# Moving the sample-state update to GpSimd and reordering folds and norm sums in a hybrid decoder layer

## What was changed

Three things change. The decay of the samples' state and the final addition go from VectorE to GpSimd, between its second and third `low_attention`; the kv multiply stays on VectorE but goes ahead of the softmax maximum. On TensorE the head sums of group 2 go between the halves of unit 6, and three norm sums each go one unit ahead. On VectorE `border_low(0)` goes ahead of copy 15, and the second fold goes behind the split of weight 19. The loads, the stores and ScalarE's stream are not touched.

```diff
--- before.py
+++ after.py
@@ -772,10 +772,11 @@
             nc.tensor.transpose(PS[0:W, 4, 0:WINDOW], sT[:], ident[:])\
                 .then_inc(S["sT_turned"], 1)
             out_part(5, 1)
-            out_units(6, 7)
+            out_part(6, 0)
             pe.wait_ge(S["hqs_done"], 1)
             pe.wait_ge(S["s_exp"], 2)
             head_sums(2, 0, TPH, 4)
+            out_part(6, 1)
             out_part(7, 0)
             pe.wait_ge(S["s_prob"], 1)
             nc.tensor.transpose(PS[:, 3, 0:W], p_s[0:W, :], ident[0:W, 0:W]).then_inc(S["sP_turned"], 1)
@@ -783,14 +784,14 @@
             out_part(8, 0)
             sample_attend()
             out_part(8, 1)
-            out_units(9, 13)
+            out_units(9, 12)
             pe.wait_ge(S["s_attc_done"], 1)
             norm_sum(("F", 1, 0))
-            out_units(13, 19)
+            out_units(12, 18)
             norm_sum(("F", 1, 1))
-            out_units(19, 20)
+            out_units(18, 19)
             norm_sum(("S", 2, 0))
-            out_units(20, OUT_TILES)
+            out_units(19, OUT_TILES)
 
             def last_sum(part):
 
@@ -882,6 +883,13 @@
 
             low_attention(0)
             low_attention(1)
+            pool.wait_ge(S["s_o_done"], 1)
+            nc.gpsimd.tensor_tensor(state_s[:].rearrange("p t b v -> p (t b) v"), state_s[:].rearrange("p t b v -> p (t b) v"),
+                                    f_s[:].rearrange("p t b -> p (t b)").unsqueeze(2).broadcast_to([P, TPH * N_SAMPLE, HEAD]),
+                                    ALU.mult).then_inc(S["sdec_done"], 1)
+            pool.wait_ge(S["kv_done"], 1)
+            pool.wait_ge(S["sdec_done"], 1)
+            nc.gpsimd.tensor_tensor(state_s[:], state_s[:], kv_s[:], ALU.add).then_inc(S["snew_done"], 1)
             low_attention(2)
             pool.wait_ge(S["x_new"], 2 * NG)
             nc.gpsimd.memset(y[:], 0.0).then_inc(S["y_zero"], 1)
@@ -1841,15 +1849,16 @@
             small = lambda bank: PS[:, bank, 0:TPH * N_SAMPLE].rearrange("p (t b) -> p t b", t=TPH)
             seq(nc.vector.tensor_tensor(qk_s[:], hi_s[:], small(7), ALU.mult))
             nc.vector.tensor_tensor(HQ[:, :, ST], qk_s[:], small(6), ALU.add).then_inc(S["hqs_done"], 1)
-            per_head = lambda ap: ap[:].rearrange("p t b v -> p (t b) v")
-            factor = lambda ap: ap[:].rearrange("p t b -> p (t b)").unsqueeze(2).broadcast_to([P, TPH * N_SAMPLE, HEAD])
-            nc.vector.tensor_tensor(per_head(state_s), per_head(state_s), factor(f_s), ALU.mult).then_inc(S["sdec_done"], 1)
             dve.wait_ge(S["s_scored"], 1)
             for n in range(2):
                 turn = nc.vector.tensor_copy(sT[:, 32 * n:32 * n + 32], PS[:, 4 + n, 0:32])
             turn.then_inc(S["sT_done"], 1)
             out_evac(4)
             out_split(7)
+            dve.wait_ge(S["hv_in"], 32)
+            nc.vector.tensor_tensor(kv_s[:].rearrange("p t b v -> p (t b) v"), kv_s[:].rearrange("p t b v -> p (t b) v"),
+                                    kg_s[:].rearrange("p t b -> p (t b)").unsqueeze(2).broadcast_to([P, TPH * N_SAMPLE, HEAD]),
+                                    ALU.mult).then_inc(S["kv_done"], 1)
             dve.wait_ge(S["sT_turned"], 1)
             sink = vecs[0:64, V_SINKP:V_SINKP + 1]
             seq(nc.vector.tensor_reduce(st_s[0:64, 0:1], PS[0:64, 4, 0:WINDOW], AX_X, ALU.max))
@@ -1857,17 +1866,12 @@
             seq(nc.vector.tensor_scalar(st_s[0:64, 2:3], st_s[0:64, 1:2], -1.0, None, ALU.mult))
             nc.vector.tensor_tensor(st_s[0:64, 3:4], sink, st_s[0:64, 1:2], ALU.subtract).then_inc(S["s_max"], 1)
             out_evac(5)
-            dve.wait_ge(S["hv_in"], 32)
-            nc.vector.tensor_tensor(per_head(kv_s), per_head(kv_s), factor(kg_s), ALU.mult).then_inc(S["kv_done"], 1)
             out_split(8)
             dve.wait_ge(S["s_exp"], 2)
             seq(nc.vector.tensor_tensor(st_s[0:64, 4:5], st_s[0:64, 4:5], st_s[0:64, 3:4], ALU.add))
             seq(nc.vector.reciprocal(st_s[0:64, 5:6], st_s[0:64, 4:5]))
             nc.vector.tensor_scalar(p_s[0:64], p_s[0:64], st_s[0:64, 5:6], None, ALU.mult).then_inc(S["s_prob"], 1)
             out_evac(6)
-            dve.wait_ge(S["sdec_done"], 1)
-            dve.wait_ge(S["kv_done"], 1)
-            nc.vector.tensor_tensor(state_s[:], state_s[:], kv_s[:], ALU.add).then_inc(S["snew_done"], 1)
             out_split(9)
             head_scaled(2)
             out_evac(7)
@@ -1891,12 +1895,12 @@
             out_split(16)
             out_evac(14)
             out_split(17)
+            border_low(0)
             out_evac(15)
-            border_low(0)
             out_split(18)
             out_evac(16)
+            out_split(19)
             fold(("F", 1, 1))
-            out_split(19)
             out_evac(17)
             out_split(20)
             border_fold(0)
```

## The program it belongs to

```python
def hgrn2_chunk(S, q, k, logf, v):
    ...
    S_new = jnp.exp(GC)[..., None] * S + jnp.einsum('bshk,bshv->bhkv', kd, v)
    return S_new, o_inter + o_intra

def mixer_output(att, ho, hg, out_g, w_o):
    B, T, _ = att.shape
    hn = rms_norm(ho, out_g) * jax.nn.silu(hg.astype(jnp.float32))
    cat = jnp.concatenate([att, hn.reshape(B, T, D_HGRN).astype(att.dtype)], axis=-1)
    return cat @ w_o

def reference(...):
    ...
        S_s, ho = hgrn2_chunk(state_hgrn[l].astype(jnp.float32), hq, hk, logf, hv)
        xs = xs + rms_norm(mixer_output(att, ho, hg, hgrn_out_g[l], w_out[l]), mix_post_g[l])
    ...
        xs = half_step_ffn(xs, ffn2_pre_g[l], ffn2_post_g[l], ffn2_w_gu[l], ffn2_w_down[l])
```

## Where the time went without the edit

| | |
|---|---|
| median of 3 runs | 2110.59 us (2110.58 to 2111.95) |
| profiled execution, own time | 2110.59 us |
| its span | 2108.8 us |
| busy: TensorE / VectorE / ScalarE / GpSimd | 97% / 52% / 28% / 3% |
| granted TensorE clock, mean | 0.995 |
| decay, kv multiply, addition of the state on VectorE | 2.285, 2.283, 2.274 us |

### Its profile

The page is one execution under the profiler, slowest core; times in us unless marked ns, Lnnn a source line. Parts: engine busy times, 40 slices in busy tenths (PEclk is TensorE's granted clock), DMA queues, the critical chain, the costliest instruction groups (busy, mean ns, idle before and its releaser), DMA issues.

```text
span 2108.8 us, 33511 instructions
## 1 busy us (share of the span) xinstructions
PE 2046.0 (97%) x13575; PEld 1979.0 (94%) x13575; DVE 1097.2 (52%) x1927; ACT 581.0 (28%) x952; POOL 69.4 (3%) x34
## 2 busy tenths in 40 slices
PE   5999999999999998999999999999999999999996
PEld 5999999999999987998888899999999999999995
DVE  4543444444444467566666668644434444444446
ACT  5211111211111134145555655411111112111112
POOL 3000000000000003000000110100000000000000
PEclk9999999999999999999999999999999999999998
DMA  3211111111111113110010154111111111111111
GB/s 123 61 51 50 39 41 50 50 40 50 50 50 50 34 31 147 40 33 31 21 31 21 63 198 160 54 51 51 50 50 40 40 50 50 40 50 50 50 31 80
DMA packets 30127, 118.53 MB, mean 56 GB/s; under 512 B 3552, under 2 KB 4456, under 8 KB 28136
## 3 DMA queue, kind: packets, MB, share of 16 engines
q1 hardware_dynamic: 30056, 117.52, 17.2%
HBM read 106.67 MB, written 10.83 MB: 56 GB/s over the span
## 4 chain that ended last, share of the span: by engine, by line
PE 92%; DVE 4%; ACT 2%; issue 1%; DMA 0%; SPq 0%; DVEq 0%; ACTq 0%
PE PS L375 25%; PE PS L376 25%; PE PS L377 25%; PE PS L506 2%; PE PS L507 2%; PE PS L508 2%; PE PS L552 2%; PE PS L698 1%; DVE resid L1355 1%; PE PS L413 1%; PE PS L700 1%; PE PS L699 1%; DVE y L1350 1%; DVE x_lo L1363 1%; ACT sm L1119 1%
## 5 line engine op out<-in xcount | busy, mean ns | idle before, releaser
L375 PE MATMUL PS<-x_hi,w_hi 128*128 128x344 f32 x2280 | 733.0, 321 | 32.3 <-DVE w_lo L1337 22.0
L376 PE MATMUL PS<-x_lo,w_hi 128*128 128x344 f32 x2280 | 728.8, 320 | 0.0
L377 PE MATMUL PS<-x_hi,w_lo 128*128 128x344 f32 x2280 | 727.7, 319 | 0.0
L375 PEld LDWEIGHTS PS<-x_hi,w_hi 128*128 128x128 f32 x2280 | 429.5, 188 | 34.7 <-issue 21.9
L376 PEld LDWEIGHTS PS<-x_lo,w_hi 128*128 128x128 f32 x2280 | 429.6, 188 | 1.0
L377 PEld LDWEIGHTS PS<-x_hi,w_lo 128*128 128x128 f32 x2280 | 429.7, 188 | 0.0
L1454 DVE TENSOR_TENSOR y<-y,PS 128x344 f32<-128x344 f32 x528 | 264.4, 511 | 182.2 <-PE PS L377 182.2
L375 PE MATMUL PS<-h,w_hi 128*128 128x344 f32 x1056 | 339.7, 322 | 0.0
L376 PE MATMUL PS<-h,w_hi 128*128 128x344 f32 x1056 | 337.6, 320 | 0.0
L377 PE MATMUL PS<-h,w_lo 128*128 128x344 f32 x1056 | 336.7, 319 | 0.0
L895 ACT ACTIVATE w_hi<-raw 128x1024 fp32r<-128x1024 f32 x156 | 161.4, 1049 | 468.3 <-PE PS L377 464.2
(11 more groups left out here) (217 smaller groups left out, 1852.6 us busy)
## 6 DMA issues: line engine op xcount, KB each, us to landing
raw<-in_w_gu SPq DMA_DIRECT2D x88, 512.0 KB, 3.6
raw<-in_w_down SPq DMA_DIRECT2D x44, 512.0 KB, 3.6
raw<-in_w_in SPq DMA_DIRECT2D x22, 512.0 KB, 3.6
raw<-in_w_out SPq DMA_DIRECT2D x19, 512.0 KB, 3.7
resid<-in_x SPq DMA_DIRECT2D x3, 1376.0 KB, 9.3
stream_x<-resid SPq DMA_DIRECT2D x3, 1376.0 KB, 5.3
resid<-stream_x SPq DMA_DIRECT2D x3, 1376.0 KB, 7.8
out_y<-resid SPq DMA_DIRECT2D x3, 1376.0 KB, 4.7
```

The costliest lines, as they stand in the source:

```text
L375: nc.tensor.matmul(PS[:, bank, :GW], wh, vh, start=(k == 0), stop=False)
L376: nc.tensor.matmul(PS[:, bank, :GW], wh, vl, start=False, stop=False)
L377: mm = nc.tensor.matmul(PS[:, bank, :GW], wl, vh, start=False, stop=(k == last))
```

## A guess before measuring

TensorE was taken to bound the stage; softmax stall 2.5 plus late fold 4.9 minus 2 given back made 5.4 us over 2110.6, so 2116.0 us, range 2112.3 to 2120.0, slower at 0.65.

## On the chip

Run time went up by 0.58%.

| | before | after |
|---|---|---|
| median | 2110.9 us | 2123.94 us |
| profiled execution, own time | 2110.59 us | 2123.23 us |
| its span | 2108.8 us | 2121.4 us |
| unit 0 of the output projection starts | 1211.28 us | 1211.87 us |
| unit 20 starts | 1310.39 us | 1322.94 us |

The changed kernel is slower by 13.0 us: the ratio is 1.0058, with a 95% interval of 1.0048 to 1.0069. Of the 12.6 us by which the span grew, 12.55 - 0.59 = 12.0 us arise between unit 0 and unit 20 of the output projection. Each unit number means the same work in both kernels.

The account below looks back on a forecast made before the run.

Parts of the forecast that it names:

- the softmax stall: Softmax scalars behind the kv multiply, head sums half a tile earlier: a stall of 1 to 5 us, taken as 2.5.
- the late fold: Norm sum of group 1: its fold ends near 1303.2 us, TensorE waits 6.3 us instead of 1.4, 4.9 us lost.
- the gain of 2: Earlier norm sum of group 0 and earlier state store: may give back up to 3 us, taken as 2 us.
- State arithmetic that leaves VectorE lies off the path: VectorE: the 4.56 us of state arithmetic leaving it don't lie on the path, because TensorE bounds this stage.
- small operations pass GpSimd: Softmax scalar steps on VectorE: they get past GpSimd's addition, so the stall is only about 1 us.
- the upper bound: Softmax scalar steps on VectorE: the small operations don't pass GpSimd, so the stall is 5 us.
- The length of a GpSimd pass: State decay and addition on GpSimd: each 2048-element pass estimated at 4.7 us, from 3.15 us for 1376 elements.

## Review

### Why the prediction was wrong in size

The direction was foreseen, and two of the three waits; the third stood in the sum as a gain, the loss of clock behind a wait was not in it, and 5.4 us of forecast loss became 13.0 us. In the sum the softmax stall measured 4.5 us for 2.5, the late fold 2.3 for 4.9, the gain of 2 was a loss of 0.9, and the clock added 4.3 that had been put at nothing.

**The main cause.** The change has TensorE, which is busy 97% of the time, ask for three sums before their inputs can be there, and delays those inputs as well. It waits 4.5 us ahead of the head sums of group 2, 0.9 us ahead of the norm sum of group 0 and 4.3 us ahead of that of group 1, and after the two long waits its granted clock is 0.50. TensorE's new order alone, on the kernel before, cost 6.6 us (2117.79 against 2111.15 us measured beside it); the state update alone cost 4.6 us (2115.74 us). With the last two norm sums put back one tile, the changed kernel took 2118.4 us, 5.5 us less.

**State arithmetic that leaves VectorE lies off the path.** Right for the old order: with the state update alone changed, TensorE's two old waits for a weight half, 1.9 us, were there again. In the changed kernel no unit of TensorE started earlier for it either, and VectorE's busy time went from 1097.2 to 1101.3 us, since what it no longer computes it now waits: a weight half took 4.63 us instead of 1.23 beside GpSimd's decay.

**The softmax stall, taken as 2.5 us between 1 (small operations pass GpSimd) and 5 (they don't).** The choice between the two failed. They don't pass: a scalar step on 64 x 1 elements with two operands in SBUF took 4.38 us instead of 0.15 and ended with GpSimd's addition, to 0.01 us. The wait was 4.5 us, and 2.7 us with the state update alone in the old order, where the head sums come half a tile later. The Trainium skill's page "SBUF — State Buffer", section "SBUF: two separate sides", calls the port pair of VectorE and GpSimd an exclusive lock, held for the whole instruction by whoever starts first, and counts a VectorE operation with two SBUF inputs in, against a GpSimd operation that reads SBUF. The trace agrees: the step of 0.15 us waited to the end of the 4.52 us addition, as the weight half of 1.23 us waited to the end of the decay. The trace of before already held one such case, a weight half on VectorE that ended 1.08 us after GpSimd's pass, so the upper bound was the likelier one.

**The length of a GpSimd pass, 4.7 us by proportion.** The addition took 4.52 us, the decay, with a broadcast factor, 3.62 us. The Trainium skill's page "GPSIMD Engine Reference", section "Elementwise — side-by-side cycle accounting", has 4497 ns for an addition of this size; the trace agrees.

**The late fold of group 1, 4.9 us.** The mechanism was right and the term too large, because it was worked out against the old times of TensorE. The fold ended 29.3 us after the norm sum of group 0 had started (1278.84 to 1308.18 us), where it had been 25.6 us (1274.65 to 1300.27 us): the border pass ahead of copy 15, and the split ahead of the fold, cost 3.7 us. By then everything was late: the fold ended 5.0 us after the 1303.2 us that had been forecast, and TensorE came free for it 7.0 us later than before (1303.97 instead of 1296.99 us). So it waited 4.3 us and not 6.3; with 1.9 us of old waits gone, 2.3 us net.

**Two microseconds given back by an earlier norm sum and an earlier store.** This step failed. The state store did start earlier (1250.29 instead of 1251.63 us), but the fold of group 0 ended at 1278.73 instead of 1274.00 us, since the late head sums had delayed all of TensorE's units and the copies behind them, and the early norm sum then waited 0.9 us for it. There was no gain to be had: with TensorE's new order alone that fold ended at 1275.72 us, and TensorE wanted it 4.2 us earlier. The same is seen where the first wait is lifted: with the kv multiply put back behind the softmax maximum, or decay and addition back on VectorE, the head sums wait 0.0 or 0.3 us, but the norm sum of group 0 waits 3.3 or 4.2, and the kernel takes 2124.1 or 2125.4 us.

**The clock, which the prediction left out.** This is the missing term. After waits of 4.5 and 4.3 us, work that had taken 2.05 us took 3.74 and 4.24 us, 3.9 us in all, at a granted clock of 0.50 (1.2 GHz), and the unit behind the second sum took 0.4 us more. With idle multiplications put into the two waits the clock stayed at 1.00 and the kernel took 2120.66 us, 3.3 us less, though nothing came sooner.

The sum as measured between unit 0 and unit 20 of the output projection: waits 4.5 + 0.9 + 4.3, less the 1.9 of before, plus 3.9 and 0.4 for the clock, is 12.1 us against 12.0. What single steps of the border and fold order cost on their own in the old order was not tried; the two parts that were run alone add up to 11.2 of the 13.0 us, and that the rest belongs to this third part is not shown.

### What to carry to other kernels

Before a consumer on the bounding engine is moved ahead, find the time at which its input is ready and the time at which the engine gets there; if they are closer than the move, the move is a wait, and lifting one such wait may only uncover the next. Work moved to GpSimd beside VectorE need not free VectorE: here VectorE was busy no less, and a two-operand SBUF step of 0.15 us waited out nearly a whole GpSimd instruction, so look at what short scalar step on a dependency chain falls into one. Price a stall of TensorE of some microseconds at more than its length, from rows of granted clock behind such a stall.

### What the runs showed of the hardware that was not expected

- The clock's price on the sum behind a wait was 1.7 and 2.2 us for waits of 4.5 and 4.3 us. It had also fallen behind waits of 2.67 us (state update alone), 3.3 us (kv multiply put back) and 4.2 us (TensorE's new order alone), and had not behind one of 0.93 us. The price did not follow the length: in the kernel after, the granted clock was still 1.00 at the end of the wait of 4.5 us and fell when TensorE was working again (1.00 up to 1251 us, 0.91 in the next microsecond, 0.50 from 1252), while behind the wait of 3.3 us it was 0.50 for 5.5 us of work (1275 to 1281 us).
- A VectorE step of 0.15 us took 4.4 to 4.6 us in all five kernels that had GpSimd's state addition. The other way, GpSimd's addition took 5.51 us instead of 4.52 where a weight subtraction of VectorE had started 0.16 us ahead of it (kv multiply put back).
- GpSimd's decay with a broadcast factor took 3.62 us, the addition of two full tensors of the same size 4.52 us.
